# A mixture-of-experts stage: per-bank waits for the small group's down products, and a second buffer for the dense group's last gated rows

## The edit

A table `out_bank` names the bank of each of the small group's 16 down products. The first 8 use banks 3 and 2 in turn, as before; of the last 8 the even ones use bank 2 and the odd ones bank 3. The one wait for the gate rows ahead of each expert's first down product is replaced: products 1, 5 and 8, which write bank 2 next, wait for the gate rows there, and product 9 waits for the last expert's up rows in bank 3 (product 8 waited for them before). The up rows of the next expert, in bank 3, wait for the second to last down product instead of the last one. The dense group's last expert gets tiles of its own for its gated rows, and they are made right behind that expert's up rows instead of behind the previous expert's last down half. No matmul, copy or load is added or taken away.

```diff
--- before.py
+++ after.py
@@ -87,7 +87,7 @@
 
 MOE = _moe_halves()
 MOE_AT = {v: n for n, v in enumerate(MOE)}
-assert MOE[MOE_AT["D", EPG - 2, 3, 1] + 1][1] >= EPG
+assert MOE[MOE_AT["U", EPG - 1, 3, 1] + 1][1] >= EPG
 THIRD_AFTER = [("U", 2 * EPG), ("U", 2 * EPG + 1), ("U", 2 * EPG + 2), ("G", 3 * EPG - 1)]
 DRAM_AT = {"G": 0, "U": 4, "D": 8}
 DENSE = EPG
@@ -301,6 +301,7 @@
         hg = [v.rearrange("p (a k c) -> p a k c", a=2, k=KT) for v in (yflat[:, 0:4096], yflat[:, 4096:8192], hflat[:, 0:4096])]
         hg_st = yflat[:, 0:2048].rearrange("p (k c) -> p k c", k=KT)
         ST_AC = {(what, i): 4 * i + k + 1 for i in range(EPG) for k, what in enumerate(("gate_high", "silu", "up_high", "low_in"))}
+        out_bank = [pm[:, 3 - d % 2, :] if d < 8 else pm[:, 2 + d % 2, :] for d in range(4 * EPG)]
         ST_DV = {}
         for kind, e, q, half_ in MOE:
             i = e - EPG
@@ -312,7 +313,7 @@
                     ST_DV[name] = len(ST_DV) + 1
         he_st = yflat[:, 2048:3072].rearrange("p (a b c) -> p a b c", a=2, b=4)
         he_hi, he_lo = yflat[:, 8192:9216], yflat[:, 9216:10240]
-        hed_hi, hed_lo = [v.rearrange("p (b c) -> p b c", b=4) for v in (he_hi, he_lo)]
+        he_halves = [(he_hi, he_lo)] * (EPG - 1) + [(yflat[:, 3072:4096], yflat[:, 11008:12032])]
         hes_hi, hes_lo = [v.rearrange("p (a b c) -> p a b c", a=2, b=4) for v in (he_hi, he_lo)]
         selT = yflat[:, 10240:11008].rearrange("p (j c) -> p j c", j=3)
         yg_hi, yg_lo = hflat[:, 4096:6144], hflat[:, 6144:8192]
@@ -818,8 +819,9 @@
                 half(o, sub, 0, 0, h_hi, h_lo, [SUB * hf_ + t for t in range(SUB)],
                      [hf_ == 0 and t == 0 for t in range(SUB)], [hf_ == 1 and t == SUB - 1 for t in range(SUB)])
 
-            def down(sub, k, o):
-
+            def down(sub, e, k, o):
+
+                hed_hi, hed_lo = [v.rearrange("p (b c) -> p b c", b=4) for v in he_halves[e]]
                 pe.wait_ge(s_lo, sub + 1)
                 if k >= 2:
                     pe.wait_ge(sem("s_me_dn"), k - 1)
@@ -953,7 +955,7 @@
                 elif kind == "U":
                     column(sub, k, (gp[:, 2, :], pm[:, 4, :])[q // 2][:, q % 2 * S:(q % 2 + 1) * S])
                 else:
-                    down(sub, 8 * e + 2 * q + k, pm[:, k, :])
+                    down(sub, e, 8 * e + 2 * q + k, pm[:, k, :])
                 if k == 0:
                     return
                 if (kind, e) == ("G", 0) and q < 2:
@@ -983,18 +985,19 @@
                 elif kind == "U":
                     if first and i:
                         pe.wait_ge(sem("s_st_dv"), ST_DV["halves", i - 1])
-                        pe.wait_ge(sem("s_st_dv"), ST_DV["out", 4 * (i if i < EPG - 1 else i - 1) - 1])
+                        pe.wait_ge(sem("s_st_dv"), ST_DV["out", 4 * (i if i < EPG - 1 else i - 1) - 2])
                     stacked(sub, k, pm[:, 3, :], hg_st, 4 * q, 0, KT - 1)
                 else:
                     d = 4 * i + q
                     if first:
                         pe.wait_ge(sem("s_st_dv"), ST_DV["halves", i])
-                        pe.wait_ge(sem("s_st_dv"), ST_DV["gate", min(i + 1, EPG - 1)])
-                        if i == EPG - 2:
-                            pe.wait_ge(sem("s_st_dv"), ST_DV["hidden", EPG - 1])
+                    if k == 0 and d in (1, 5, 8):
+                        pe.wait_ge(sem("s_st_dv"), ST_DV["gate", (d + 7) // 4 - 1 if d < 8 else EPG - 1])
+                    if k == 0 and d == 9:
+                        pe.wait_ge(sem("s_st_dv"), ST_DV["hidden", EPG - 1])
                     if d >= 2 and k == 0:
                         pe.wait_ge(sem("s_st_dv"), ST_DV["out", d - 2])
-                    stacked(sub, k, pm[:, 3 - d % 2, :], he_st[:, e % 2, :, :], 0, 0, 3)
+                    stacked(sub, k, out_bank[d], he_st[:, e % 2, :, :], 0, 0, 3)
                     if (e, q, k) == (2 * EPG - 2, 2, 1):
                         turned_small(2 * EPG - 1)
 
@@ -1514,7 +1517,7 @@
             def high_large(e):
 
                 act.wait_ge(sem("s_me_he2"), e + 1)
-                A.activation(he_hi, hef, ACT.Copy).then_inc(sem("s_me_hhi"), 1)
+                A.activation(he_halves[e][0], hef, ACT.Copy).then_inc(sem("s_me_hhi"), 1)
 
             def high_small(e):
 
@@ -1565,7 +1568,7 @@
             for n, (kind, e, q, k) in enumerate(MOE):
                 j = e // EPG - 1
                 split(2 * U_MOE + n + RING)
-                if n and MOE[n - 1] == ("D", EPG - 2, 3, 1):
+                if n and MOE[n - 1] == ("U", EPG - 1, 3, 1):
                     high_large(EPG - 1)
                 if k == 0:
                     continue
@@ -2268,7 +2271,7 @@
             def low_large(e):
 
                 dve.wait_ge(sem("s_me_hhi"), e + 1)
-                lower(he_lo, he_hi, hef, sem("s_me_he"))
+                lower(he_halves[e][1], he_halves[e][0], hef, sem("s_me_he"))
 
             def low_small(e):
 
@@ -2323,17 +2326,17 @@
                     ys = y_st[:, q * 512:(q + 1) * 512]
                     dve.wait_ge(s_sub, 2 * U_MOE + MOE_AT[kind, e, q, 1] + 1)
                     if i == 0:
-                        V.tensor_copy(ys, pm[:, 3 - k % 2, :]).then_inc(sem("s_st_dv"), 1)
+                        V.tensor_copy(ys, out_bank[k]).then_inc(sem("s_st_dv"), 1)
                     else:
                         dve.wait_ge(sem("s_st_dv"), ST_DV["out", k - 4])
-                        V.tensor_tensor(ys, ys, pm[:, 3 - k % 2, :], ALU.add).then_inc(sem("s_st_dv"), 1)
+                        V.tensor_tensor(ys, ys, out_bank[k], ALU.add).then_inc(sem("s_st_dv"), 1)
                 if (kind, e, q) == ("D", 2 * EPG - 2, 2):
                     low_small(2 * EPG - 1)
 
             for n, (kind, e, q, k) in enumerate(MOE):
                 j = e // EPG - 1
                 split(2 * U_MOE + n + RING)
-                if n and MOE[n - 1] == ("D", EPG - 2, 3, 1):
+                if n and MOE[n - 1] == ("U", EPG - 1, 3, 1):
                     low_large(EPG - 1)
                 if kind == "D" and e < DENSE:
                     folded_large(n, q, k)
```

## What the kernel has to compute

```python
gate_w = p_grp * p_exp
expert_id = g_sel * EXPERTS_PER_GROUP + e_sel
combine = jnp.sum(jax.nn.one_hot(expert_id, N_EXPERTS, dtype=f32) * gate_w[..., None], axis=1)
y = jnp.zeros((B * S, D), f32)
for e in range(N_EXPERTS):
    he = jax.nn.silu(t @ w_e_gate[e]) * (t @ w_e_up[e])
    y = y + combine[:, e:e + 1] * (he @ w_e_down[e]).astype(f32)
```

## Baseline

| | |
|---|---|
| time, median of 3 runs | 3223.19 us (3222.93 to 3225.08) |
| the profiled execution: its own time | 3226.01 us |
| its span | 3224.2 us |
| TensorE (PE) busy, share of the span | 93% |
| weight load (PEld) | 87% |
| VectorE (DVE) | 65% |
| ScalarE (ACT) | 48% |
| chain that ended last: PE / issue / DVE / ACT | 63% / 26% / 8% / 3% |
| stretch 895 to 1260 us (dense and small group mixed): PE busy | 322.8 of 365 us |
| granted TensorE clock in its five windows | 0.98, 0.96, 0.96, 0.94, 0.91 |
| DMA share in the same windows | 0.85, 0.76, 0.76, 0.74, 0.74 |

### Profiler output for the unedited kernel

One profiled execution on the slowest core, in us unless ns is written; L12 is line 12 of the kernel. 1 busy time (PEld: TensorE's weight loads), 2 busy tenths in 40 slices (PEclk: granted clock), 3 DMA queues, 4 the chain that ended last, 5 costly groups with the idle time before them and its releaser, 6 DMA issues.

```text
span 3224.2 us, 57006 instructions
## 1 busy us (share of the span) xinstructions
PE 3004.9 (93%) x22340; PEld 2796.3 (87%) x22340; DVE 2087.7 (65%) x2928; ACT 1535.5 (48%) x2106; POOL 88.0 (3%) x113
## 2 busy tenths in 40 slices
PE   6989999987998888999799999999997899999998
PEld 6978888875987777777699999999996899999998
DVE  5766666665476667888767766776675555555544
ACT  4444444433354455677645544544453444444443
POOL 0000000000000000000000000000001000000000
PEclk9999999997999999999899999999998899999999
DMA  5433333311587777899544444444452455555554
GB/s 194 147 95 121 117 120 120 119 59 52 150 260 232 241 247 259 313 328 347 194 133 144 148 143 140 152 148 143 146 158 83 150 181 178 181 181 181 179 181 137
DMA packets 232518, 548.16 MB, mean 170 GB/s; under 512 B 17280, under 2 KB 99456, under 8 KB 232320
## 3 DMA queue, kind: packets, MB, share of 16 engines
q1 hardware_dynamic: 230240, 539.54, 51.5%
q0 software_dynamic: 1936, 5.64, 0.7%
q10 hardware_dynamic: 144, 0.19, 0.0%
HBM read 540.05 MB, written 2.10 MB: 168 GB/s over the span
## 4 chain that ended last, share of the span: by engine, by line
PE 63%; issue 26%; DVE 8%; ACT 3%; POOL 0%; DVEq 0%; ACTq 0%; POOLq 0%
PE gp L489 17%; PE gp L490 17%; PE gp L491 17%; PE pm L553 3%; DVE arena L2008 2%; PE pm L541 2%; DVE w_lo L1816 1%; ACT w_hi L1252 1%; DVE arena L1840 1%; PE pm L531 1%; DVE h_both L1828 0%; PE pm L1178 0%; POOL arena L417 0%; PE pm L656 0%; PE pm L737 0%
## 5 line engine op out<-in xcount | busy, mean ns | idle before, releaser
L1816 DVE TENSOR_TENSOR w_lo<-stage,w_hi 128x1024 fp32r<-128x1024 f32 x1018 | 1234.8, 1223 | 700.6 <-ACT w_hi L1252 690.7
L1252 ACT ACTIVATE w_hi<-stage 128x1024 fp32r<-128x1024 f32 x1018 | 1063.7, 1055 | 838.1 <-PE gp L491 620.9
L489 PE MATMUL gp<-h_both,w_hi 128*128 128x256 f32 x4432 | 1298.3, 293 | 50.2 <-DVE h_both L1828 24.0
L490 PE MATMUL gp<-h_both,w_hi 128*128 128x256 f32 x4432 | 1259.8, 284 | 0.0
L491 PE MATMUL gp<-h_both,w_lo 128*128 128x256 f32 x4432 | 1259.0, 284 | 0.0
L489 PEld LDWEIGHTS gp<-h_both,w_hi 128*128 128x128 f32 x4432 | 855.9, 193 | 75.3 <-DVE h_both L1828 26.4
L490 PEld LDWEIGHTS gp<-h_both,w_hi 128*128 128x128 f32 x4432 | 856.6, 193 | 3.3 <-issue 1.7
L491 PEld LDWEIGHTS gp<-h_both,w_lo 128*128 128x128 f32 x4432 | 855.4, 193 | 0.0
L489 PE MATMUL gp<-y_both,w_hi 128*128 128x256 f32 x978 | 285.7, 292 | 18.3 <-issue 7.3
L490 PE MATMUL gp<-y_both,w_hi 128*128 128x256 f32 x978 | 279.8, 286 | 0.0
L491 PE MATMUL gp<-y_both,w_lo 128*128 128x256 f32 x978 | 279.5, 286 | 0.0
(11 more groups left out here) (507 smaller groups left out, 3533.6 us busy)
## 6 DMA issues: line engine op xcount, KB each, us to landing
stage<-in_stream SPq DMA_DIRECT2D x1018, 512.0 KB, 4.3
x<-in_x SPq DMA_DIRECT2D x4, 512.0 KB, 6.6
arena<-c POOLq DMA_DIRECT2D x16, 128.0 KB, 2.3
out<-arena SPq DMA_DIRECT2D x4, 512.0 KB, 2.6
arena<-in_lora POOLq DMA_DIRECT2D x8, 192.0 KB, 2.9
arena<-arena POOLq DMA_DIRECT2D x16, 64.0 KB, 2.5
c<-in_c POOLq DMA_DIRECT2D x1, 896.0 KB, 4.9
c<-in_c SPq DMA_DIRECT2D x1, 704.0 KB, 13.3
```

Of the source, the lines that this page charges most:

```text
L489: T.matmul(o, w_hi[:, slot, w], hi[:, k, :], start=first[t], stop=False)
L490: T.matmul(o, w_hi[:, slot, w], lo[:, k, :], start=False, stop=False)
L1252: A.activation(w_hi[:, slot, :], stage[:, k, :], ACT.Copy).then_inc(s_hi, 1)
L1816: V.tensor_tensor(w_lo[:, slot, :], stage[:, sub % SLOTS, :], w_hi[:, slot, :].bitcast(F32), ALU.subtract).then_inc(s_lo, 1)
```

## Timing with the edit

Run time went down by 1.0%.

The kernel after takes 3190.3 us (3189.18 to 3192.06), the kernel before 3223.06 us measured beside it. The ratio is 0.9898, with a 95% interval of 0.9881 to 0.9915: 32.8 us, or 1.0%, are gone. The profiled execution of after has a span of 3188.1 us.

What follows compares the result with a forecast made beforehand. The prediction took TensorE to set the pace in the mixed dense and small stretch, with loads having time to spare. 25.3 + 9 - 6 = 28 us gives 3195 us, range 3188 to 3205 us.

Steps and rivals of the forecast that it cites:

- sum of 28 us: Mixed stretch: 25.3 us of waits plus 9 us of half-speed work less 6 us given back, which gives 3195 us.
- All six waits would go: Mixed stretch: five waits before small stages' first matmuls and one before the dense group's last down product go, 25.3 us.
- The waits lay on the path: Mixed stretch: TensorE sets the pace, nothing else is short, and loads have time to spare (DMA share 0.74 to 0.85).
- A half-speed piece behind each wait: After such a wait TensorE runs about 3.1 us of work at half clock, 1.6 us lost; six waits, estimated 9 us.
- 6 us come back through the ring of three: Weight split no longer catches up during waits: 0.7 us per place, 4 us, plus 2 us for the gated rows.
- The way to end slower at 3230 us: ScalarE, blocked on dense gated rows, and VectorE fall behind with splits; every wait returns for `w_lo`; slower: chance 0.02.

## Looking back

### Why the prediction was right

The cause of the 32.8 us is that six long waits of TensorE went away in the stretch where the dense and the small group alternate, each with a piece of half-speed work behind it. The prediction said 3195 us, in a range of 3188 to 3205; the kernel took 3190.3 us. Its sum of 28 us was too small: the stretch gave 31.1 us and the medians 32.8. Every step held; two terms of the sum were off by about 1.5 us each, both to the same side, so that the time came out close to the fast end of the range.

**All six waits would go, 25.3 us: right.** The trace of before has them at 4.45, 4.18, 3.31, 4.46, 4.80 and 4.02 us, 25.22 in all, and the trace of after has none. In five of them a stage of the small group (the experts with at most 64 tokens) followed directly on another small half, and its first matmul waited for rows or a bank whose last reader was just starting. The sixth was the last down product of the dense group (which computes all 256 tokens), which waited for its gated rows. The new waits name the reader of that very bank, and where the dependence is real (the second down product of an expert writes the bank of the gate rows) it stands two small and two dense halves later, some 7.6 us of TensorE's work, by which time it is met. With the bank waits changed alone the kernel took 3195.55 us; with the dense group's second buffer alone 3216.91 us. In the traces the two parts are worth 26.0 and 5.5 us of the stretch, and the whole 31.1: they add up, within what the slow work behind one and the same wait varies from trace to trace (0.6 us in one place, 1 us in another).

**The waits lay on the path: right.** The stretch became 31.1 us shorter when they went. Around them the loads had time to spare (DMA share 0.74 to 0.85 before, 0.82 to 0.88 after), and behind the stretch the rest of the program takes as long as before, 1971.6 against 1972.0 us.

**A half-speed piece behind each wait, 1.6 us lost, 9 us in all: right in kind, somewhat too small.** The prediction read one place, 3.1 us of slow work, and it was one of the short ones; six times its 1.6 us is 9.6, and the sum took 9. Start-to-start times in the trace of before, above those at full speed, give 2.0, 1.6, 1.6, 1.6, 2.7 and 2.1 us behind the six waits, 11.6 in all. These counts also hold the slower start of the first matmul behind a wait, 0.31 us to the next one instead of 0.23 even at full speed. The stretch says 10.4 us by difference: 31.1 saved, less 25.2 of waits, plus 4.5 given back. The direct test agrees: the kernel before, with its waits kept but 26 throwaway matmuls put into each, took 3211.23 us instead of 3222.89. Only 0.2 to 1.7 us of idle time are left in each of them, its granted clock is 1.00 where it was 0.96, and so 11.7 us are gained with no dependence changed. So about a third of the gain of this change, 10.4 of 31.1 us, is the clock.

A pair of rows of the kernel before shows the two levels, 1.2 and 2.4 GHz, in one place: the last slow matmuls behind the wait for the last down product of the second small expert, and the first at full speed.

```profile
1105.25 0.41 PE L489 MATMUL gp<-h_both,w_hi 128*128 128x256 f32 x1
1105.46 0.39 PE L490 MATMUL gp<-h_both,w_hi 128*128 128x256 f32 x1
1105.67 0.30 PE L491 MATMUL gp<-h_both,w_lo 128*128 128x256 f32 x1
1105.81 0.28 PE L489 MATMUL gp<-h_both,w_hi 128*128 128x256 f32 x1
1105.93 0.28 PE L490 MATMUL gp<-h_both,w_hi 128*128 128x256 f32 x1
```

The starts stand 0.21 us apart at the lower level and 0.12 at the upper. The Trainium skill, page "TensorE: Matmul & The Clock Gate", section "Wait — 56ns, not 53.3ns?", gives N / 1.2 GHz while the array is cold, and N / 2.4 GHz + 2.5 ns once warm; by these formulas 213 and 109 ns are the estimates for 256 columns. The trace agrees with the first; at the upper level it shows 120 ns, and the measurement decides. By the starts in the rows the loss per matmul is 0.09 us rather than the half of 0.21.

**6 us come back through the ring of three: right in kind, too large.** The prediction took off 4 us because the split of the weights, which runs only three halves ahead, no longer catches up during a long wait, and 2 us for the moved gated rows. The ordinary waits for the weight split (and one of 0.67 us that the profile calls issue) grew by 4.5 us in the trace, from 17.0 to 21.5. With the bank waits changed alone they grew by 3.3 us, 0.66 at each of five places, where 0.7 at each of six had been taken. The moved gated rows cost 1.2 us instead of 2. The new wait in the timeline of the kernel after, with what ScalarE and VectorE did ahead of it (L1255 and L1819 are the two steps of the split, L1520 and L1831 those of the gated rows, L832 the first matmul of a dense half):

```profile
1145.30 1.06 ACT L1520 ACTIVATE y_both<-arena 128x1024 fp32r<-128x1024 f32 x1 [2.80 <-DVE arena L2300]
1146.26 2.94 ACT L1255 ACTIVATE w_hi<-stage 128x1024 fp32r<-128x1024 f32 x3
1146.39 1.23 DVE L1831 TENSOR_TENSOR y_both<-arena,y_both 128x1024 fp32r<-128x1024 f32 x1
...
1147.53 1.22 DVE L1819 TENSOR_TENSOR w_lo<-stage,w_hi 128x1024 fp32r<-128x1024 f32 x1
...
1148.80 0.39 PE L832 MATMUL pm<-y_both,w_hi 128*128 128x256 f32 x1 [1.21 <-DVE w_lo L1819]
```

The copy (1.06 us) and the subtraction (1.23 us) of the gated rows stand between two splits, the next split ends at 1148.75, and TensorE waits 1.21 us for it.

**The way to end slower at 3230 us, that the splits fall behind and every wait comes back as one for `w_lo`: it did not come.** 4.5 of 25.2 us came back. ScalarE does stand still for 2.80 us ahead of the gated rows, waiting for VectorE's product, but the ring covers most of that.

**The sum.** With the measured terms it is 25.2 + 10.4 - 4.5 = 31.1 us for the stretch, where the prediction had 25.3 + 9 - 6 = 28. The remaining 1.7 us up to the 32.8 of the medians are not explained by the stretch. The kernel before varied from 3217.93 to 3226.46 us over fifteen executions, and its profiled execution is 3.0 us above its median; so they are within what one trace can differ from a median. What they consist of stays open.

### What to carry to other kernels

When stages alternate on one engine, look at the first instruction of each stage for a wait on something that ended just before it; make it wait for the last reader of the very bank it writes, and choose the banks so that the real dependence falls a few pieces of work later. Count a wait of 3 to 5 us on TensorE with the work behind it: here it was worth 1.6 to 2.8 us more than it lasted, counted from start to start, and 1.7 us on average by the length of the stretch. Take off what the next buffer gives back, read from the ordinary waits that are there already, 0.66 us of 4.2 in this case.

### What the runs showed of the hardware that was not expected

The length of the half-speed work does not follow from the wait alone. The same wait of 4.18 us ahead of the same matmuls was followed by 3.1 us of slow work in the kernel before and by 5.3 us in the one where two waits were put back, which cost 1.6 and 2.5 us. Behind the 4.80 us wait it lasted 5.9 us in the kernel before and 4.6 us in the one with the second buffer alone. One place measured once is no good figure for six.

Shorter waits can also be followed by the lower clock, but need not be. At the end of the mixed stretch TensorE waits 2.30 us for `w_lo` in every kernel; these are the kernel after's matmuls there and its windows around them:

```profile
1216.47 0.77 PE L843 MATMUL gp<-w_hi,y_both 128*128 128x512 f32 x1 [2.30 <-DVE w_lo L1819]
1217.04 0.63 PE L844 MATMUL gp<-w_lo,y_both 128*128 128x512 f32 x1
...
1219.58 0.39 PE L844 MATMUL gp<-w_lo,y_both 128*128 128x512 f32 x1
```

```profile
1210.00:1216.00 6.00, 4.18 (x30) 3.55 (x28) 4.94 (x6) 3.59 (x4) 0.00 (x0) 1.00 0.85 280
1216.00:1220.00 4.00, 3.53 (x9) 2.86 (x10) 2.00 (x3) 0.53 (x1) 0.00 (x0) 0.57 0.83 269
```

The granted clock is 0.57 there, and the matmuls take about 0.6 us up to 1219.17 and 0.39 from 1219.58. It was the same in the kernel before (0.57 from 1252 to 1256 us) and with the bank waits changed alone (0.57 from 1222 to 1226 us). In the other three kernels (the second buffer alone, the waits filled, two waits put back) the same wait of 2.30 us ahead of the same matmuls was followed by full speed: 0.39 us per matmul, and a granted clock of 1.00 in the 4 us behind it. The length of the wait does not decide it, and what does stays open. The waits of 0.6 to 1.3 us in the mixed stretch, and those of up to 1.7 us that were left when TensorE was kept busy, were followed by matmuls at full speed.
